# Weighted x in other memory, x in four pieces around the first panel's halves, and six areas that join the panel buffers sooner

## The diff under test

- The weighted x goes to `A2` and `vT` (`gained(k)`), not back into `hn`. So VectorE weights a piece as soon as it has arrived, without waiting for its square; ScalarE makes the high parts ahead of the squares. GpSimd's product with `rs` reads `gained(k)` and writes `hn`; two waits on it are added on VectorE, ahead of the next writes of `A2` and `vT`.
- x is loaded in four pieces of 0.5 MB, with the halves of the first panel behind the first and the second piece. TensorE starts the first projection with the first half there.
- The products `nrb`, `nrk` and `bonus` come ahead of the levels, no more behind the first level, so the three slots `A3`, `kT` and `vT` join sooner, four panels further ahead in the row.
- Two areas of 1 MB become slots that were none: `tmp`, behind the step `s2`, and `own` (`ybon`, `gT`, `yq`, `qT` in one piece), behind `rwkv_o`. What lay in `tmp` late in the kernel moves to `chain`, and the squares of the memory tokens take half the space, in two rounds. The slots `A2`, `MT`'s second half, `gates` and `hn` still join behind the same events, one or two panels further back in the row.
- Three small loads share one semaphore.

```diff
--- before.py
+++ after.py
@@ -74,7 +74,8 @@
 AT_PANEL["out"] = list(range(SHARED, PANELS))
 SPLIT = sorted(AT_PANEL["k"] + AT_PANEL["v"])
 GROUP = 4
-X_PIECES = ((0, 4), (4, 8), (8, KD))
+X_PIECES = ((0, 4), (4, 8), (8, 12), (12, KD))
+X_SEMS = 4
 QUARTERS = 4
 QW, QK = PW // QUARTERS, KD // QUARTERS
 PAIR_AT = {19: "k0", 21: "k1", 39: "k2", 42: "k3", 55: "v0", 58: "v1"}
@@ -136,11 +137,9 @@
 
 WORKS = (["x_ss"] + [f"k_ss{j}" for j in range(4)] + ["ma0", "ma1", "qk_ss", "qk_ss2", "ma2", "ma3"]
          + [f"mak{g}" for g in range(4)] + ["rot_q", "rot_k", "v_T"] + [f"fb{j}" for j in range(3)]
-         + ["sc0", "sc1"] + [f"fk{j}" for j in range(3)] + [f"fv{j}" for j in range(4)] + ["pT0", "pT1", "o"])
+         + ["sc0", "sc1"] + [f"fk{j}" for j in range(3)] + [f"fv{j}" for j in range(4)] + ["pT0", "pT1", "o", "nrb", "nrk", "bonus"])
 for _l in range(1, LEVELS):
     WORKS += [f"{n}_{_l}" for n in ("x0", "x1", "z0", "x2", "z1", "x3", "z2", "z3")]
-    if _l == 1:
-        WORKS += ["nrb", "nrk", "bonus"]
 for _c in range(NCH):
     WORKS += [f"w{_c}", f"u{_c}", f"s{_c}" if _c < NCH - 1 else "y"]
 WORKS += ["yT", "mem_ss", "h2_ss", "kx_ss0", "kx_ss1", "xq_ss", "xs", "xpT", "xo", "h3_ss"]
@@ -167,9 +166,10 @@
 
 
 JOINS = [AT_PANEL["v"][-1] + 1 + RING] + [used_before("bonus") + RING + n for n in (2, 3, 4)]
-JOINS += [used_before("w0") + RING + n for n in (2, 3)] + [used_before("w3") + RING + n for n in (3, 4)]
+JOINS += [used_before("w0") + RING + n for n in (2, 3)] + [used_before("s2") + RING + 3]
+JOINS += [used_before("w3") + RING + n for n in (4, 5)]
 LENT, LENT_TO = RING, used_before("w0") - 1
-JOINS += [AT_PANEL["mix"][-1] + 16, AT_PANEL["xv"][3] + 17, AT_PANEL["xv"][3] + 18]
+JOINS += [AT_PANEL["rwkv_o"][-1] + 17, AT_PANEL["mix"][-1] + 18, AT_PANEL["xv"][3] + 19, AT_PANEL["xv"][3] + 20]
 LATE = len(JOINS)
 SLOT, BEFORE = [], []
 _held = {}
@@ -232,7 +232,7 @@
         self.eng.wait_ge(self.sem, self.n)
 
 
-SEMS = """panel_used raw_out turned work_done lora2_done const_in param_in pos_in mask_in band_in side_in zeros x_sq x_sum x_ms x_root rs_ready
+SEMS = """panel_used raw_out turned work_done lora2_done const_in param_in pos_in small_in zeros x_sq x_sum x_ms x_root rs_ready
 hn_gained hn_ready trig_arg trig_ready lw_mixed lor_act k_mixed k_sq v_mixed kk_max kk_root sigmoids lex_ready decays
 xg_out xg_mixed xg_act r_out prep_b prep_k prep_a prep_r rk_ready kv_out q_out qk_sq qk_ms qk_root qk_normed roped
 vnat_out ident_ready mak_ready nr_ready flip_out x_out t_ready w_out u_out s_out var_ready std_ready
@@ -256,7 +256,7 @@
         bank_free = [sem(f"bank_free{b}") for b in range(BANKS)]
         work_free = [sem(f"work_free{b}") for b in range(4)]
         tail_in = [sem(f"tail_in{j}") for j in range(3)]
-        x_in = [sem(f"x_in{j}") for j in range(len(X_PIECES))]
+        x_in = [sem(f"x_in{j}") for j in range(X_SEMS)]
 
         NB = PAIRS * NCH
         ring = sb("ring", RING, PW)
@@ -271,7 +271,7 @@
         kT, vT = sb("kT", PAIRS, S + 1), sb("vT", PAIRS, S + 1)
         vecs = sb("vecs", 5, PAIRS, S)
         A1, A2, A3, A4, tmp = (vecs[:, n, :, :] for n in range(5))
-        pinc, pend, ybon = sb("pinc", PAIRS, CH), sb("pend", PAIRS, NCH), sb("ybon", PAIRS, CH)
+        pinc, pend = sb("pinc", PAIRS, CH), sb("pend", PAIRS, NCH)
         with ExitStack() as early:
             parts = lambda name, *shape: early.enter_context(nc.sbuf_tensor(name, [P, *shape], R))
             xhi, xlo = parts("xhi", KD, S), parts("xlo", KD, S)
@@ -280,7 +280,9 @@
         MT, TT = MTT[:, 0:NB, :], MTT[:, NB:2 * NB, :]
         X = sb("X", 2, 8, CH)
         gates = sb("gates", 2 * KD, CH)
-        gT, yq, qT, rT = sb("gT", PAIRS, CH), sb("yq", PAIRS, HD), sb("qT", PAIRS, CH), sb("rT", PAIRS, CH + 1)
+        own = sb("own", 4 * PAIRS, CH)
+        ybon, gT, yq, qT = (own[:, PAIRS * n:PAIRS * n + PAIRS, :] for n in range(4))
+        rT = sb("rT", PAIRS, CH + 1)
         chain = sb("chain", PAIRS * 9, CH)
         b_nat = chain[:, 0:PAIRS * 3, :]
         state, wsb, usb, yc, nrb, nrk = (chain[:, PAIRS * n:PAIRS * n + PAIRS, :] for n in range(3, 9))
@@ -292,6 +294,7 @@
         vnat, oT = avT, qT
 
 
+        gained = lambda k: A2[:, k, :] if k < PAIRS else vT[:, k - PAIRS, 1:S + 1]
         flat = lambda ap: ap.rearrange("p a b -> p (a b)")
         cut = lambda ap, n0, n, k: ap[:, n0:n0 + n].rearrange("p (k t) -> p k t", k=k)
         T = flat(A1).rearrange("p (b t) -> p b t", t=CH)
@@ -301,8 +304,8 @@
         MTf, Xf = flat(MTT[:, :, :]), X[:, :, :, :].rearrange("p a b c -> p (a b c)")
         k_squares, A2f = A4, flat(A2)
         memn = hn
-        late34 = vecs[:, 3:5, :, :].rearrange("p a b c -> p (a b c)")
-        x_squares = mem_squares = cut(late34, 0, KD * S, KD)
+        x_squares = cut(vecs[:, 3:5, :, :].rearrange("p a b c -> p (a b c)"), 0, KD * S, KD)
+        mem_squares = cut(flat(A4), 0, KD // 2 * S, KD // 2)
         ang, turns, red = Xf[:, 0:P], cut(Xf, P, 2 * P, 2), cut(Xf, 3 * P, 2 * P, 2)
         trig, posf = cut(Xf, 5 * P, 2 * P, 2), Xf[:, 7 * P:8 * P]
         gf = flat(gates[:, :, :])
@@ -311,13 +314,12 @@
         kTf, vTf, rTf = (flat(t[:, :, :]) for t in (kT, vT, rT))
         h = cut(Xf, 0, KD * CH, KD)
         xq, xq_r = cut(rTf, 0, XH * CH, XH), rTf[:, XH * CH:2 * XH * CH]
-        h_sq, hn2 = cut(late34, 0, 1024, KD), cut(late34, 1024, 1024, KD)
-        sil = late34[:, 2048:2560].rearrange("p (b n) -> p b n", b=2)
-        h_own, res = late34[:, 2560:3072], late34[:, 3072:3584]
-        h_sums = cut(late34, 3584, 2 * CH, 2)
+        h_sq, hn2 = cut(flat(A4), 0, 1024, KD), cut(flat(A4), 1024, 1024, KD)
         chf, hnf = flat(chain[:, :, :]), flat(hn[:, :, :])
         hid, mem_sums = cut(chf, 0, KF * CH, KF), cut(chf, KF * CH, 4 * XL, 4)
         vx = cut(chf, 0, 2 * XH * XD, 2)
+        sil, h_own, res = cut(chf, KF * CH, 2 * FT * CH, 2), chf[:, 3328:3840], chf[:, 3840:4352]
+        h_sums = cut(chf, 4352, 2 * CH, 2)
         kx, kx_r = cut(chf, 1024, XH * XL, XH), chf[:, 2048:2048 + XH * XL]
         xp, xpT, ox = cut(chf, 3072, 512, 2), cut(chf, 3584, 512, 4), cut(chf, 4096, 256, XH)
         v_tmp = cut(chf, 8 * PAIRS * CH, 2 * S, 2)
@@ -327,7 +329,7 @@
         late = [(chf[:, 3 * PAIRS * CH:7 * PAIRS * CH], used("v")), (flat(A3), step_done("nrb")), (kTf[:, 0:PW], step_done("nrk")),
                 (vTf[:, 0:PW], (work_free[WORK["bonus"] % 4], WORK["bonus"] // 4 + 1)),
                 (MTf[:, 0:PW], step_done(f"x3_{LEVELS - 1}")), (flat(A1), step_done(f"x3_{LEVELS - 1}")),
-                (A2f[:, 0:PW], step_done(f"w{NCH - 1}")), (MTf[:, PW:2 * PW], step_done(f"u{NCH - 1}")), (gf, used("mix")),
+                (flat(tmp), step_done(f"s{NCH - 2}")), (A2f[:, 0:PW], step_done(f"w{NCH - 1}")), (MTf[:, PW:2 * PW], step_done(f"u{NCH - 1}")), (flat(own[:, :, :]), used("rwkv_o")), (gf, used("mix")),
                 (hnf[:, 0:PW], used("xv")), (hnf[:, PW:2 * PW], used("xv"))]
         slot = lambda i: ring[:, SLOT[i], :] if SLOT[i] < RING else late[SLOT[i] - RING][0]
         four_wide = lambda i: slot(i).rearrange("p (n k f) -> p k n f", n=4, k=KW)
@@ -358,9 +360,10 @@
         @block.sync
         def _(sp):
             for j, (k0, k1) in enumerate(X_PIECES):
-                sp.dma_start(hn[:, k0:k1, :], a["x"][:, k0:k1, :]).then_inc(x_in[j], 16)
-                if j == 0:
-                    sp.dma_start(slot(0), a["panels"][0]).then_inc(panel_full[0], 16)
+                sp.dma_start(hn[:, k0:k1, :], a["x"][:, k0:k1, :]).then_inc(x_in[j % X_SEMS], 16)
+                if j < 2:
+                    at = slice(j * PW // 2, (j + 1) * PW // 2)
+                    sp.dma_start(slot(0)[:, at], a["panels"][0][:, at]).then_inc(x_in[2] if j else panel_full[0], 16)
             for i in range(1, PANELS):
                 if i == SPLIT[0] + 1:
                     sp.dma_start(cst[:, :], a["constants"]).then_inc(s["const_in"], 16)
@@ -405,13 +408,13 @@
             def small_load(n):
 
                 if n == 0:
-                    pool.dma_start(lvl[:, :, :], a["level_masks"]).then_inc(s["mask_in"], 16)
+                    pool.dma_start(lvl[:, :, :], a["level_masks"]).then_inc(s["small_in"], 16)
                 elif n == 1:
                     pool.dma_start(posi, a["positions"].broadcast_to([P, P])).then_inc(s["pos_in"], 16)
                 elif n == 2:
-                    pool.dma_start(band[:, :], a["band"]).then_inc(s["band_in"], 16)
+                    pool.dma_start(band[:, :], a["band"]).then_inc(s["small_in"], 16)
                 elif n == 3:
-                    pool.dma_start(side[:, :], a["side"]).then_inc(s["side_in"], 16)
+                    pool.dma_start(side[:, :], a["side"]).then_inc(s["small_in"], 16)
 
             for m in range(len(SPLIT)):
                 q, t = QUARTERS * m + QUARTERS - 1, QUARTERS - 1
@@ -421,7 +424,7 @@
                 for k in range(2 * m - 2, 2 * m) if 0 < m <= KD // 2 else ():
                     if k == 0:
```

(77 more changed lines are left out.)

## What the kernel has to compute

```python
hn = rms_norm(h, norm_mix[l])
proj = hn @ w_in[l]
q, k, v, p_rwkv, gates = jnp.split(proj, [...], axis=-1)
...
o_att = window_sink_attention(q, k, v, att_sinks[l]) @ w_att_o[l]
o_rwkv = rwkv7_time_mix(p_rwkv, ...) @ w_rwkv_o[l]
g_att, g_rwkv = jnp.split(jax.nn.sigmoid(gates), 2, axis=-1)
h = h + (g_att * o_att + g_rwkv * o_rwkv) @ w_mix_out[l]
h = h + memory_cross_attention(rms_norm(h, norm_cross[l]), rms_norm(mem, norm_mem[l]), ...)
h = h + swiglu(rms_norm(h, norm_ffn[l]), w_ffn_in[l], w_ffn_out[l])
```

## The kernel as it stood

| what | value |
|---|---|
| median of 3 runs | 812.23 us (810.79 to 877.29) |
| the profiled execution: its own time | 810.82 us |
| its span, slowest core | 808.8 us (803.8 to 808.8 over the cores) |
| PE busy | 698.5 us, 86% |
| DVE, ACT, POOL busy | 237.7, 175.4, 47.7 us |
| DMA moved | 249.94 MB, mean 309 GB/s |
| chain that ended last | PE 59%, DMA 34%, DVE 4% |

### One profiled run, no edit

How to read it: one execution, slowest core, us unless ns; L and a number is a source line. 1 busy time by engine, 2 the same in 40 slices (tenths; PEclk the granted TensorE clock), 3 DMA queues, 4 the chain that set the end, 5 groups by cost and what they waited for, 6 DMA issues and landing times.

```text
span 808.8 us, 13233 instructions; the slowest of 8 cores (803.8 to 808.8 us)
## 1 busy us (share of the span) xinstructions
PE 698.5 (86%) x5838; PEld 387.8 (48%) x5838; DVE 237.7 (29%) x365; ACT 175.4 (22%) x303; POOL 47.7 (6%) x46
## 2 busy tenths in 40 slices
PE   4999999999999999989999999997666666676675
PEld 3877778654455565553358694442221222222121
DVE  3748946956513332113460431100000000000000
ACT  4475745132631111012110112201000000000000
POOL 0354422000000000000000000000000000000000
PEclk9999999999999999999999999999999999999999
DMA  8984454999798999989999999999999999999996
GB/s 266 342 252 156 168 210 159 321 330 295 243 327 269 327 341 346 340 284 338 343 349 344 323 348 340 346 331 340 344 347 343 324 347 344 348 331 342 340 344 232
DMA packets 44536, 249.94 MB, mean 309 GB/s; under 512 B 3968, under 2 KB 4096, under 8 KB 17984
## 3 DMA queue, kind: packets, MB, share of 16 engines
q1 hardware_dynamic: 43888, 246.14, 90.2%
q0 software_dynamic: 448, 2.88, 1.1%
q10 hardware_dynamic: 144, 0.08, 0.1%
HBM read 248.83 MB, written 0.26 MB: 308 GB/s over the span
## 4 chain that ended last, share of the span: by engine, by line
PE 59%; DMA 34%; DVE 4%; issue 1%; ACT 1%; SPq 0%; ACTq 0%; DVEq 0%
PE st L513 13%; DMA ring<-in_panels 10%; PE st L534 9%; PE st L473 7%; PE mb L561 7%; DMA vecs<-in_panels 4%; DMA hn<-in_panels 4%; DMA gates<-in_panels 4%; DMA ring<-in_out_panels 4%; DMA vecs<-in_out_panels 4%; DMA kT<-in_panels 4%; PE st L964 4%; PE st L590 3%; PE st L592 2%; PE st L591 2%; PE st L705 2%
## 5 line engine op out<-in xcount | busy, mean ns | idle before, releaser
L534 PE MATMUL st<-ring,vecs 128*64 128x512 f32 x328 | 78.6, 607 | 24.8 <-DMA ring<-in_panels 24.8
L1761 DVE TENSOR_TENSOR chain<-st,vecs 128x256 f32<-128x256 f32 x11 | 4.7, 424 | 226.5 <-ACT vecs L1364 226.5
L513 PE MATMUL st<-ring,hn 128*64 128x512 f32 x248 | 67.6, 601 | 0.0
L534 PEld LDWEIGHTS st<-ring,vecs 128*64 128x64 f32 x328 | 22.9, 138 | 74.8 <-issue 44.2
L1051 ACT ACTIVATE by_tokens<-st,rs 128x512 f32<-128x512 f32 x23 | 15.8, 687 | 194.4 <-PE st L534 194.4
L473 PE MATMUL st<-hn,ring 128*128 128x256 f32 (+1 forms) x256 | 45.6, 341 | 11.2 <-DMA ring<-in_panels 11.2
L590 PE MATMUL st<-whi,xhi 128*128 128x512 f32 x128 | 51.3, 401 | 2.4 <-DVE wlo L1422 1.8
L592 PE MATMUL st<-wlo,xhi 128*128 128x512 f32 x128 | 49.9, 390 | 0.0
L591 PE MATMUL st<-whi,xlo 128*128 128x512 f32 x128 | 49.9, 390 | 0.0
L1090 ACT ACTIVATE whi<-ring 128x512 fp32r<-128x512 f32 x64 | 40.1, 631 | 44.0 <-PE st L592 41.9
L473 PEld LDWEIGHTS st<-hn,ring 128*128 128x128 f32 x256 | 40.9, 199 | 15.3 <-DMA ring<-in_panels 11.2
(11 more groups left out here) (368 smaller groups left out, 1027.8 us busy)
## 6 DMA issues: line engine op xcount, KB each, us to landing
ring<-in_panels SPq DMA_DIRECT2D x130, 1024.0 KB, 16.9
vecs<-in_panels SPq DMA_DIRECT2D x25, 1024.0 KB, 30.4
MTT<-in_panels SPq DMA_DIRECT2D x15, 1024.0 KB, 31.4
kT<-in_panels SPq DMA_DIRECT2D x10, 1024.0 KB, 26.4
vT<-in_panels SPq DMA_DIRECT2D x10, 1024.0 KB, 27.8
hn<-in_panels SPq DMA_DIRECT2D x10, 1024.0 KB, 33.4
ring<-in_out_panels SPq DMA_DIRECT2D x9, 1024.0 KB, 33.5
chain<-in_panels SPq DMA_DIRECT2D x5, 1024.0 KB, 12.4
```

What stands on the lines that cost most here:

```text
L513: last = mm(b[q, :], tokens(k), w[n][:, k % KW * NC:(k % KW + 1) * NC], start=k == 0, stop=k == kd - 1)
L534: last = mm(b[halves[k % 2], :], tokens(k), w[:, k % KW * NC:(k % KW + 1) * NC], start=k < 2, stop=k >= kd - 2)
```

## A guess before measuring

From about 360 us on DMA bandwidth sets the end, so only earlier DMA standstills save time. 812.2 less 1.7 (TensorE's start) less 1.5 (tmp) is about 809 us; predicted 808.7 us, 8 times in 10 between 804.5 and 812.5.

## Measured

New time over old: 0.9973, so close to no change.

| | before | after |
|---|---|---|
| median | 812.36 us | 810.22 us |
| ratio to before | | 0.9973, 95% interval 0.9961 to 0.9984 |
| profiled execution: time, span of the slowest core | 810.82, 808.8 us | 810.05, 808.0 us |
| span, mean of the eight cores | 806.1 us | 805.1 us |
| PE busy | 698.5 us | 694.3 us |

0.27% of 812.4 us is 2.2 us (1.3 to 3.2 by the interval). The prediction had 3.5 us. The slowest core is core 6 before and core 0 after; to compare like with like, core 6 is shown in both.

A forecast was written before the change was run, and what follows sets the result against it.

The forecast's parts named there:

- The DMA engines set the end, and a gain must be a lead in loaded panels: From about 360 us on, DMA bandwidth bounds (share 0.98, 335 GB/s); time is saved only where DMA stands still before that.
- TensorE ends its first projections 1.5 to 2 us sooner, and keeps that: At the start, half a panel fewer ahead lets TensorE begin about 1.5 us sooner; 1.7 us is left at the end.
- The 0.27 us for each matmul: First projection before the change: TensorE begins at 11.17 us and runs 64 matmuls without a gap, 0.27 us each.
- The earlier slots A3, kT and vT fill the hole at 250 us, and that gain is given back near 340 us: They fill 3.4 us of DMA time at 250 to 260 us; full slots near 340 us give that gain back.
- tmp fills 1.5 us that are idle from 350 to 360 us: Slot tmp joins behind s2, about 352 us, and can fill 1.5 us of DMA time still idle at 350 to 360 us.
- Moving the products ahead doesn't stall TensorE: Moving nrb, nrk and bonus ahead shouldn't stall TensorE: VectorE, making their inputs, is busy only 1.18 us from 220 to 230 us.

## Review

### Why the time fell by 2.2 us and not by 3.5

The main cause is the earlier start of TensorE. With only x weighted into other memory, in four pieces around the halves of the first panel, and nothing changed in the slots, the kernel took 0.998 of the time before (0.9967 to 0.9993): 1.6 us less by the ratio, 1.0 us by the medians, 1.1 us by the span averaged over the eight cores. With all changes except this start it took 1.0015 (0.9991 to 1.004), so no gain that shows. The rest is what the other parts add on top of the start. It comes with the products `nrb`, `nrk` and `bonus` moved ahead of the levels, 0.6 to 0.8 us by the span averaged over the cores, and not with the new slots `tmp` and `own`, from which no gain shows.

Point by point:

- *The DMA engines set the end, and a gain must be a lead in loaded panels.* Right. From 420 us on the DMA share is 0.97 to 0.98 both before and after. The lead in landed bytes, 0.72 MB at 780 us on the mean of the cores, makes 2.1 us at 0.341 MB/us, and the medians differ by as much (812.36 to 810.22 us), but that is in part chance: the two executions that were traced ended only 1.0 us apart, and with the start alone, with `tmp` and `own` no slots, and with the products put back, the lead made 1.2, 0.8 and 0.3 us where the medians were 1.0, 1.3 and 1.7 us lower. The Trainium skill says in "DMA: Bandwidth & Descriptors", section "Bandwidth", that with both cores of an HBM domain streaming each gets about 358 GB/s. The traces here show 339 to 342 GB/s on every core from 420 to 790 us, 5% less, and that measured rate is what bytes are turned into time with.
- *TensorE ends its first projections 1.5 to 2 us sooner, and keeps that.* Right for the end of the projections, 1.59 us on the mean of the cores (27.45 to 25.86 us). The first panel's first half let TensorE begin 1.5 us sooner (9.92 to 8.40 us, mean of the cores). The 0.27 us for each matmul was a mean of two paces: on core 6, before the change, the first fourteen ran at 0.43 us each, until 17.24 us, and the others at 0.22 us; after it the first ten ran at 0.43 us. The forecast counted no waits for x; within the 64 matmuls TensorE waited 0.8 us before the change and 1.1 us after it, mean of the cores. With the start alone the lead is 0.49 MB at 300 us, 0.41 at 345 and 0.42 at 780 us, which is 1.2 to 1.4 us; the time fell by 1.0 to 1.6 us, of 1.7 us forecast.
- *The earlier slots A3, kT and vT fill the hole at 250 us, and that gain is given back near 340 us.* Right for the loads. With the slots changed and the start put back the lead over the kernel before was 0.60 MB at 280 us and 0.05 MB at 345 us. As the same number of slots is full by then, the next load hangs on TensorE's use of a panel, however early the ones before it had landed.
- *tmp fills 1.5 us that are idle from 350 to 360 us.* This is the step that failed, by its size. Without `tmp` and `own` as slots, and all else changed, the kernel took 0.998 (0.9966 to 0.9994) of the time before, against 0.9973 for the whole change: 0.6 us at the point estimate, and not told from nothing. The span averaged over the eight cores was 805.2 us without the two slots and 805.4 us with them, ±0.5 us, so 1.5 us is out. The 1.5 us had been read from core 6 alone, the slowest before, whose DMA share was 0.85 from 350 to 360 us; the other seven stood at 0.94 to 1.01, and the mean of 0.96 leaves 0.4 us. The moment was off too: `tmp` joins behind `s2`, forecast at about 352 us, and `s2`, which takes some 2 us, began at 345.7 us on the mean of the cores before (348.4 us on core 6) and at 343.3 us after. On core 6 `tmp` joins at 345.6 us, and the wait that ends at that moment stays: from 340 to 350 us the DMA share, mean of the cores, is 0.84 before and 0.87 after.
- *Moving the products ahead doesn't stall TensorE.* Right, and it did more: a pause of 0.7 to 1.7 us inside the first of them, on six of eight cores before and on none after, went away. The prediction had no term for that. With the products put back behind the first level the pause came back, and the span averaged over the cores was 0.6 us longer than with the whole change (±0.4), and 0.8 us longer than with the products ahead and no `tmp` and `own` (±0.4). By the time of the slowest core this isn't resolved: 0.998 (0.9968 to 0.9993) of the time before with the products back. Without the new start the slots and the move together earned nothing that shows, known to ±0.8 us.

So the sum had one term about right (1.7 us forecast, 1.0 to 1.6 measured), one far too large (1.5 us forecast, none that shows), and lacked one of 0.6 to 0.8 us. That 810.2 us came within 1.5 us of the forecast is in part luck, as the last two errors partly cancel.

### What to carry to other kernels

Where the tail is a stream at full DMA bandwidth, count the bytes landed by a few moments in both traces: the course of the difference shows where a lead is won and where it is given back. Its size at the end is no measure of a gain of 1 or 2 us when it comes from one execution of each; the span averaged over all cores and many executions is. A slot that joins earlier but leaves the same number of slots by the next full stretch gives its lead back there; what stays is an earlier use of the panels. Read idle time that a change is to fill on all cores, not on the slowest, and only behind the moment from which the new slot can be used.

### What the runs showed of the hardware

TensorE paused for 0.7 to 1.7 us between the 11th and the 12th matmul of a product; the profile finds nothing that it waited for and puts it down to "issue". It stood at the same matmul in the kernel before and in the one with the products put back, on six of eight cores, and was on no core after the change, where the same product comes some 19 us sooner. The trace has a 16 KB load of the instruction queue beginning at 244.2 us, just ahead of the pause that begins at 244.88 us on core 6 before. The other cores have it alike. In the kernel before, in the one with the products put back and in the one with the start alone, 24 cores in all, the 12th matmul began 1.25 to 1.6 us after a 16 KB load of that queue had landed. Where the load landed late the pause was long (landed 245.06 us, pause 1.69 us), and where it landed well ahead there was none (landed 242.31 us, 11th matmul at 243.7 us). So the traces fit a wait for instructions; no run moved the load by itself.

TensorE's first matmuls ran at half pace: 0.43 us from one to the next, then 0.22 us, with no idle time between them. The pace doubled at 17.24 us in the kernel before and at 12.29 us after the change on core 6, after 6.1 and 4.4 us of work, at the first entry of the record of the granted clock. These are the spacings of the lower and the upper of the clock's two levels, 1.2 and 2.4 GHz, one to two; the window rows print 1.00 for both stretches.
